# Order of the sums of squares in four RMS norms of a two-block transformer kernel

## The diff under test

VectorE adds up the squares of tile `t - 2` after it has added tile `t` to the residual, and after the last tile those of tiles 5 and 6. TensorE sums the squares of tile 7 first and those that VectorE has added up (tiles 0 to 6) after them. No operation is added or removed.

```diff
@@ TensorProgram.norm_sums
         if j == "norm1_2":
-            sums = [(x, m.sum_columns[:, c, :]) for c, x in enumerate((buffers.inverse, buffers.value[:, 3, :], last))]
+            sums = [(last, m.sum_columns[:, 2, :]), (buffers.inverse, m.sum_columns[:, 0, :]),
+                    (buffers.value[:, 3, :], m.sum_columns[:, 1, :])]
         else:
-            sums = [(x, m.ones[:, 0:2]) for x in (buffers.inverse, last)]
-        nc.tensor.wait_ge(*s.summed.at(j, KT - 2))
+            sums = [(x, m.ones[:, 0:2]) for x in (last, buffers.inverse)]
         for c, (squares, columns) in enumerate(sums):
-            if c == len(sums) - 1:
+            if c == 0:
                 nc.tensor.wait_ge(*s.squared.at(j, KT - 1))
+            if c == 1:
+                nc.tensor.wait_ge(*s.summed.at(j, KT - 2))
@@ VectorProgram
+    def late_squares(self, j, t):
+
+        if t >= 2:
+            self.squares(j, t - 2)
+        if t == KT - 1:
+            self.squares(j, t - 1)
+
@@ VectorProgram.mixer_out, and in the same way in the loops of "norm1_2", "norm2_2" and "final2"
         for t in range(KT):
-            if t >= 1:
-                self.squares("ln2", t - 1)
             nc.vector.wait_ge(*s.tile.at("w_out", t))
             nc.vector.tensor_tensor(m.h[:, t, :], k.tile_bank(("w_out", t)), m.h[:, t, :], ALU.add).then_inc(
                 *s.added.up("w_out", t))
+            self.late_squares("ln2", t)
```

More of the change, by code:

```diff
@@ L2368, in experts @@
         for t in range(KT):
-            if t >= 1:
-                self.squares("norm1_2", t - 1)
             nc.vector.wait_ge(*s.tile.at("down", NG - 1, t))
@@ L2373, in experts @@
                 *s.added.up("experts", t))
+            self.late_squares("norm1_2", t)
     def second_projections(self):
@@ L2483, in second_out @@
         for t in range(KT):
-            if t >= 1:
-                self.squares("norm2_2", t - 1)
             self.out_tile("w_out_2", t)
+            self.late_squares("norm2_2", t)
     def mlp(self):
@@ L2497, in mlp @@
         for t in range(KT):
-            if t >= 1:
-                self.squares("final2", t - 1)
             nc.vector.wait_ge(*s.tile.at("mlp_2", 7, t))
@@ L2502, in mlp @@
                                            ALU.add).then_inc(*s.added.up("mlp", t))
+            self.late_squares("final2", t)
 class PoolProgram:
```

## The computation

```python
def rms_norm(x, g):
    xf = x.astype(jnp.float32)
    y = xf * lax.rsqrt(jnp.mean(xf * xf, axis=-1, keepdims=True) + RMS_EPS)
    return (y * g.astype(jnp.float32)).astype(x.dtype)

# first block
h = h + jnp.concatenate([da, go], axis=-1) @ w_out
hn = rmsnorm(h, ln2_w)                          # "ln2" in the kernel
h = h + peer_ffn(hn, ...)
x = rmsnorm(h, final_norm_w)                    # "final1", together with "norm1_2"
# second block
hn_lat = modulate(rms_norm(x, norm1_g), sh1, sc1)
h_lat = x + g1 * (mix_lat @ w_out_2)
hn = modulate(rms_norm(h_lat, norm2_g), sh2, sc2)   # "norm2_2"
h_lat = h_lat + g2 * (jnp.square(jax.nn.relu(hn @ mlp_w1)) @ mlp_w2)
return rms_norm(h_lat, final_norm_g)            # "final2"
```

## Where the time went without the edit

| what | value |
|---|---|
| median of 3 executions | 2353.7 us (2352.68 to 2358.15) |
| profiled execution | 2351.1 us, span 2349.8 us |
| busy TensorE / VectorE / ScalarE / GpSimd | 93% / 65% / 38% / 31% |
| chain that ended last, by engine | PE 54%, DVE 24%, DMA 14%, ACT 3% |
| TensorE idle before line 634, until `norm_inverse` was there | 36.4 us, 4 times |
| VectorE idle before line 1880, until ScalarE's squares were there | 21.3 us, 19 times |
| mean granted clock of TensorE | 0.959 |

### Profiler output for the unedited kernel

How to read it: one execution, slowest core, us unless ns; L and a number is a source line. 1 busy time by engine, 2 the same in 40 slices (tenths; PEclk the granted TensorE clock), 3 DMA queues, 4 the chain that set the end, 5 groups by cost and what they waited for, 6 DMA issues and landing times.

```text
span 2349.8 us, 31219 instructions
## 1 busy us (share of the span) xinstructions
PE 2178.6 (93%) x12667; PEld 1270.3 (54%) x12743; DVE 1522.6 (65%) x2554; ACT 896.7 (38%) x1066; POOL 739.2 (31%) x548
## 2 busy tenths in 40 slices
PE   5999889888999988999999999999979988999998
PEld 3565554455565555777656555555545455444444
DVE  2557663338979999999578888888868174433002
ACT  4433452333333423666433333333333354444110
POOL 4311001311414342322123333334417401544540
PEclk8999899998999999999999999999979999999999
DMA  5114562215868777778899999999721311232300
GB/s 195 66 46 144 179 213 74 91 37 197 319 245 290 269 275 256 290 289 310 301 361 375 376 383 379 379 384 371 271 101 61 106 55 36 72 108 108 143 36 36
DMA packets 194479, 483.39 MB, mean 206 GB/s; under 512 B 10672, under 2 KB 93648, under 8 KB 188320
## 3 DMA queue, kind: packets, MB, share of 16 engines
q1 hardware_dynamic: 154624, 334.65, 40.1%
q0 software_dynamic: 39712, 146.74, 16.5%
HBM read 428.92 MB, written 52.43 MB: 205 GB/s over the span
## 4 chain that ended last, share of the span: by engine, by line
PE 54%; DVE 24%; DMA 14%; ACT 3%; issue 3%; POOL 2%; SPq 1%; DVEq 0%; ACTq 0%; POOLq 0%
PE psum L559 14%; PE psum L560 14%; PE psum L558 14%; DMA expert_act<-act_dram 11%; DVE weight_low L1968 6%; DMA rows_b<-peer_v_dram,row_index 2%; DVE row_sum L2197 2%; PE psum L956 2%; POOL weight_low L2518 2%; PE psum L748 1%; DVE hidden_low L2364 1%; DVE rows_a L2184 1%; DVE rows_b L2184 1%; DVE expert_act L2359 1%; PE psum L839 1%
## 5 line engine op out<-in xcount | busy, mean ns | idle before, releaser
L558 PE MATMUL psum<-x_high,weight_high 128*128 128x384 bf16 (+3 forms) x1826 | 640.7, 351 | 39.9 <-DVE weight_low L1968 24.1
L559 PE MATMUL psum<-x_low,weight_high 128*128 128x384 bf16 (+3 forms) x1845 | 647.3, 351 | 12.1 <-DVE x_low L1859 5.9
L560 PE MATMUL psum<-x_high,weight_low 128*128 128x384 bf16 (+3 forms) x1844 | 645.5, 350 | 0.6
L1270 ACT ACTIVATE weight_high<-weight_stage 128x4096 bf16<-128x4096 f32 (+2 forms) x100 | 356.2, 3562 | 241.7 <-PE psum L560 129.1
L2518 POOL TENSOR_TENSOR weight_low<-weight_stage,weight_high 128x512 bf16<-128x512 f32 (+1 forms) x237 | 308.8, 1337 | 431.3 <-ACT weight_high L1270 431.3
L558 PE MATMUL psum<-hidden_high,weight_high 128*128 128x384 bf16 x1024 | 335.4, 328 | 10.0 <-DVE hidden_low L2364 10.0
L559 PE MATMUL psum<-hidden_low,weight_high 128*128 128x384 bf16 x1024 | 335.4, 328 | 0.0
L560 PE MATMUL psum<-hidden_high,weight_low 128*128 128x384 bf16 x1024 | 335.3, 327 | 0.0
L1968 DVE TENSOR_TENSOR weight_low<-weight_stage,weight_high 128x4096 bf16<-128x4096 f32 x69 | 304.8, 4417 | 36.2 <-ACT weight_high L1270 36.2
L558 PEld LDWEIGHTS psum<-x_high,weight_high 128*128 128x128 bf16 (+1 forms) x1856 | 186.2, 100 | 210.8 <-DVE weight_low L1968 28.6
L560 PEld LDWEIGHTS psum<-x_high,weight_low 128*128 128x128 bf16 (+1 forms) x1856 | 185.9, 100 | 158.9 <-issue 13.4
(11 more groups left out here) (349 smaller groups left out, 2969.9 us busy)
## 6 DMA issues: line engine op xcount, KB each, us to landing
weight_stage<-peer_u_dram SPq DMA_DIRECT2D x32, 2048.0 KB, 8.6
weight_stage<-peer_v_dram SPq DMA_DIRECT2D x32, 2048.0 KB, 11.6
weight_stage<-mlp_w_dram SPq DMA_DIRECT2D x16, 2048.0 KB, 8.0
weight_stage<-ada_w_dram SPq DMA_DIRECT2D x12, 2048.0 KB, 8.0
act_dram<-norm_value SPq DMA_DIRECT2D x128, 192.0 KB, 10.1
gate_dram<-gate_matrices SPq DMA_DIRECT2D x12, 2048.0 KB, 12.2
gates<-gate_dram SPq DMA_DIRECT2D x32, 768.0 KB, 16.7
expert_act<-act_dram SPq DMA_DIRECT2D x32, 768.0 KB, 18.5
```

The source lines that it names most:

```text
L558: self.nc.tensor.matmul(out, left[0], right[0], start=first, stop=False)
L559: self.nc.tensor.matmul(out, left[0], right[1], start=False, stop=False)
L560: return self.nc.tensor.matmul(out, left[1], right[0], start=False, stop=last)
L1270: nc.scalar.activation(k.block_view(m.w_high, n % SPLITS, n), k.block_view(m.w_stage, n % STAGES, n), ACT.Copy).then_inc(*s.w_high.up(n))
```

## A guess before measuring

The prediction took VectorE to be last in "norm1_2" and "norm2_2", and TensorE's last tile to bound "ln2" and "final2". Its terms, 5.2 + 3.5 - 2.9 = 5.8 us off, gave about 2348.0 us, range 2343.5 to 2351.5 us.

## On the chip

The edit hardly moved the run time (-0.41%).

| | before | after |
|---|---|---|
| median | 2353.19 us (2348.94 to 2358.15, 6 runs) | 2343.45 us (2337.46 to 2349.36, 6 runs) |
| ratio | 1 | 0.9959, 95% interval 0.9944 to 0.9974 |
| profiled execution, its span | 2351.1 us, 2349.8 us | 2345.29 us, 2344.0 us |
| mean granted clock | 0.959 | 0.960 |

The kernel is 0.41% faster: 9.6 us (0.0041 x 2353.19), with an interval of 6.1 to 13.2 us. The span of the profiled execution alone fell by 5.8 us.

A forecast was written before the change was run, and what follows sets the result against it.

The forecast's parts named there:

- norm1_2: Norm between the two blocks, still bound by VectorE: `norm_inverse` 1.7 us earlier, 1.84 us of tile 7's sums hidden; 3.5 us off.
- norm2_2: Norm ahead of the MLP: VectorE's waits for ScalarE go, sums end at about 1987.5 to 1988.2 us; 5.2 us off.
- "ln2" and "final2": Two norms bound by TensorE's last tile: 1.0 us added to each, up to 0.9 us more by clock; 2.9 us for both.
- strongest rival: Behind the norms, weight splits set the next stage's start: gains lost, 2.9 us stay, about 2356.6 us; chance of slower 0.05.

## Afterwards

### Why the prediction had the direction and most terms right, and the gain too small

The main cause of the gain is that VectorE no longer waits for ScalarE between tiles in the two norms in which VectorE is last. In the norm between the two blocks ("norm1_2") and in the norm ahead of the MLP ("norm2_2") each tile cost VectorE about 0.7 us of waiting for ScalarE's 0.63 us square of the tile just added, some 4.9 us in each norm. Now VectorE adds up the squares two tiles behind, and these waits are gone: with two tiles of distance the last residual tile of "norm2_2" starts 8.42 us after the first instead of 13.74 us, and that norm ends 6.5 us sooner after its start; "norm1_2" ends 3.4 us sooner. The 5.3 us by which the last tile comes sooner are more than half of the whole gain of 9.6 us. A kernel with the distance alone kept 4.5 us of the 5.6 us that "norm2_2" gains up to its root, while one with the new order of the sums alone was slower than before, by 3.5 us (1.2 to 5.6).

The distance alone isn't enough, though: that kernel took 0.9990 (0.9979 to 1.0001) of the time before. Two additions of squares, 1.48 us, now stand behind the last residual tile, and with the old order TensorE waits for them before its first group of sums. In "norm2_2" that group starts 10.71 us after the first residual tile, and with the new order 9.98 us, as TensorE sums the last tile's squares while VectorE still adds. This overlap, which the two halves of the change make only together, gives 1.8 of the 3.4 us that "norm1_2" gains (28.02 us before, 26.42 us with the distance alone, 24.65 us with both). Without it the norm ahead of the feed-forward part of the first block ("ln2") lost 2.6 us and the last norm ("final2") 2.4 us, where the whole change costs them 1.95 and 1.00 us.

The forecast was 2348.0 us, a gain of 5.8 us, with a range of 2343.5 to 2351.5 us. Measured were 2343.45 us, a gain of 9.6 us by the ratio, at the lower edge of the range. The forecast gave 0.63 to a time within 0.3% of before and 0.32 to a faster one; the measured ratio is 0.9959 (0.9944 to 0.9974), so it was the faster one. Step by step:

- "norm2_2", forecast as a gain of 5.2 us: the mechanism was right, the size was off. Its root came 5.6 us sooner after the first residual tile (11.93 us instead of 17.55 us), since both groups of sums ran at 2.4 GHz (1.02 and 1.03 us instead of 1.84 and 1.85 us), where the forecast took the middle of a range for their clock. The spread behind them ran at 2.4 GHz as well, 1.16 us instead of 2.08 us. Together 6.5 us. The last 0.9 us are not the change's to keep: in another kernel with the same instructions and waits in this norm the spread took 2.08 us again, at a granted clock of 0.50 instead of 0.95. The Trainium skill says in "TensorE: Matmul & The Clock Gate", in the section "What's actually happening", that the window in which activity is watched is free-running and doesn't start with the kernel's own work. By that rule, the same code may meet either clock, and these traces agree that it does: 1.16, 1.20 and 2.08 us behind the same 1.60 us of waiting. That the window is the reason is not shown here.
- "norm1_2", forecast as a gain of 3.5 us: 3.4 us in the trace. Its last residual tile starts 4.9 us sooner after the first (about 4 forecast), and the sum of the other squares is there 1.6 us sooner (1.7 forecast). The forecast that its sums of the last tile's squares would hide behind VectorE's late additions held; TensorE began them 6.79 us after its last matmul, while VectorE was still adding.
- "ln2" and "final2", forecast as a loss of 2.9 us for both: 1.95 and 1.00 us. These are bound by TensorE's last tile, the sums of the first seven tiles had run for nothing while ScalarE squared the last one, and the change moved them behind it. In "ln2" 0.9 us of the loss are its spread at 1.2 GHz (2.08 us instead of 1.16 us); in another kernel with the same code there it took 1.45 us, so this part is scatter of the clock, and that the sum of both came out at 2.9 us is partly luck. With both norms put back as they were, the trace has both losses gone and the kernel took 0.9951 (0.9935 to 0.9968) of the time before; the interval overlaps that of the whole change.
- The step that failed: the forecast counted four norms, those whose loops on VectorE are changed. But the function that orders the sums serves six. In the first norm of the kernel ("ln1") and in that of the context ("ctx"), ScalarE runs ahead of VectorE, tile 7's squares are ready well before the sum of the others, and their matmuls now fill that wait: a gain of 1.7 us and 0.9 us. With the old order in these two alone, both were gone again (17.61 us to the root of "ln1" against 15.94 us). These 2.6 us and the 1.3 us missing from "norm2_2" make up the 3.8 us between the forecast and the measured gain, to within 0.1 us. That holds for the stretches of the traces; in the stretch behind "ln1", which the change leaves alone, the granted clock scatters by more than "ln1"'s gain (375.10 to 378.54 us), so it isn't shown that this part of the gain reaches the end.
- The forecast's strongest rival was that the weight splits behind the norms set when the next stage goes on, so that the gains are lost and the losses stay, about 2356.6 us. They were not lost. The stretch from "norm1_2"'s first scaled tile to the first residual tile of "norm2_2" took 256.80 us before and 255.92 us after ("ctx" lies in it), and the one from "norm2_2"'s first scaled tile to the last residual tile of "final2" took 340.93 and 341.20 us. "ln2"'s loss passed on too: from its first scaled tile to the first residual tile of "norm1_2" it was 1276.46 us both before and after (1275.8 to 1277.6 us in the other traces).

### What to carry to other kernels

When an engine works on what another engine makes from its own last result, put one more piece of work between the two. It pays where that engine is last, here 0.7 us for each tile, and nothing where it waits for a third engine anyway. The work put off piles up behind the last result, so see that another engine has something to do meanwhile. Ahead of a final sum, ask for each place which operand is ready last: what is ready sooner goes first, and that can differ from norm to norm (here the new order gained 1.3 to 1.7 us in "ln1", and alone it lost 1.0 to 1.4 us, the clock left aside, in each of the four norms where VectorE keeps pace with ScalarE). And look up every caller of a changed helper, not only the loops that the diff shows: a quarter of the gain, as the traces have it, lay in two callers that it doesn't name.

### What was not expected of the hardware

The two halves of the change took +3.5 us (1.2 to 5.6) and -2.4 us (-4.9 to +0.2) alone and -9.6 us together; this is order and waits for the most part. The chip's part was the clock: of TensorE's groups of eight small float32 matmuls, those of the spread took from 1.16 to 2.08 us, and that changed between kernels that do the same there. The stretch ahead of "ln2", which no kernel here changes, took 375.10 to 378.54 us; one group of eight matmuls of attention scores in it took 1.87 us before and 2.81 us after the change. Such a difference is a third of the whole gain, so a single span could not have been used to size it.
